# Long convolutions with one fold operation less, the own back transform between pieces 13 and 14, and the last expert rows summed on TensorE

## The chip, the cores and the metric

The kernel runs on the 8 cores of one Trainium2 chip, as one program on each core, without traffic between the cores. The metric is the device time of the slowest core in microseconds. Times of before: 993.99 us median of three runs (993.72 to 994.99).

## What is computed

One encoder layer on a sequence of 512 tokens with 2048 channels. Each core returns 64 tokens. Cut to the parts that the change touches:

```python
def fft_long_conv(u, kf, d):
    L = u.shape[1]
    uf = jnp.fft.rfft(u, n=2 * L, axis=1)
    y = jnp.fft.irfft(uf * kf[None], n=2 * L, axis=1)[:, :L]
    return y + u * d.astype(jnp.float32)

def hyena(hy, conv_w, conv_b, kf, hy_bias):
    u = short_conv(hy, conv_w, conv_b).astype(jnp.float32)
    v, x1, x2 = jnp.split(u, HY_ORDER + 1, axis=-1)
    gates = (x1, x2)
    z = v
    for o in range(HY_ORDER):
        z = gates[o] * fft_long_conv(z, kf[:, o], hy_bias[o])
    return z.astype(hy.dtype)

# reference(), the layer
mix = group_rms_norm(jnp.concatenate([attn, hyo], -1), mix_norm_g[l]) @ w_out[l]
h = layer_norm(alpha * h + mix, ln1_g[l], ln1_b[l])
ffn = peer(h, ...)          # 8 heads x 16 picked experts per token
h = layer_norm(alpha * h + ffn, ln2_g[l], ln2_b[l])

# peer(), for the picked experts e_ with gates g_
a = jnp.einsum('tkd,td->tk', U[e_], h_).astype(jnp.float32)
w = (g_ * jax.nn.gelu(a, approximate=False)).astype(V.dtype)
return jnp.einsum('tk,tkd->td', w, V[e_])
```

The convolutions run over 1024 channels; the other 1024 of the mixed row come from attention.

## The kernel before

The program has three stages: an opening (filters of the convolutions), a projection stage (weights of the input projection), and `mixing_and_experts_stage`, in which the whole change lies. In that stage each engine has its own list of instructions, written out by hand, and waits on semaphores of the others.

**Long convolutions** (`LongConvs`). The channels are cut into 4 column units of 256, the frequencies of a unit into 2 pieces; with 2 convolutions this makes 16 pieces (m = 0 to 15). A piece on TensorE is 8 matmuls (L1301): 4 on the even tokens (real and imaginary part), 4 on the odd ones. ScalarE copies the even half out of PSUM (`keep_even`, L1320), VectorE makes even + odd and even - odd in PSUM (`fold`, L1326 and L1327), and multiplies with the filter's spectrum (L1338, L1339, L1340, L1344). GpSimd combines the products to the output spectrum Y (L1359, L1366, L1367); for piece 15 VectorE does that itself. After two pieces of the first convolution comes a back transform of 16 matmuls (`back`, L1312), which VectorE gates (`gate`, L1351) into the input of the second convolution. `STEPS` is TensorE's order, `READS` VectorE's. Four sets of two PSUM banks go round over the steps: `bank_free` makes a step wait for the reader of the step four before it.

**Mixing** (`Mixing`). Each core needs the second convolution for its own 64 tokens alone: `Mixing.back(c)`, c = 0 and 1, 16 matmuls of 32 rows (L1418). VectorE gates and squares the result (`gate`, L1433, L1436), ScalarE takes the root, VectorE normalises (L1449, L1451), TensorE turns it (`turn`, L1456), VectorE weighs it (L1467), and eight `product`s (L1494, 4 matmuls each) with the rows of w_out follow: 0 to 3 on c = 0, 4 to 7 on c = 1. `attention` (L1478) puts the attention's part into the same banks. The second norm, the query projection (L1667, weights wq loaded by SyncE) and the picks of the experts follow; the first pick starts the gathers.

**Experts** (`Experts`). For each of 64 picks (`PICKS`) one indirect DMA of GpSimd fetches 128 rows (64 tokens, two halves of the heads) of U and V, 16 KB each, into one of 7 places. VectorE takes the dot product with h1 (`dot`, L1923), ScalarE makes GELU times gate (L1947, L1950), and VectorE adds weight times V row to `expert_sums` (`add`, L1973), whose count frees the place for a later gather. The last 4 picks come apart: their U rows early (`last_dot`), their V rows last, the very last in four quarters of 512 columns. `fold` on TensorE adds the two 64-row halves of the sums with a fold matrix; two of the last V rows go straight through TensorE with the weight in the fold matrix (`pair_weights`, L2008), VectorE adds the other two (`add_last`, L1980, L1988). The last norm (`vector_norm`) and the store end the program. `keep_clock` (L271) issues matmuls on ones whose result nobody reads.

SyncE's list loads spectra, w_out rows and the 16 blocks wq, each behind a wait: w_out row 7 and wq 9 behind `u_ready` of piece 15, wq 0 and 2 behind the first own back transform, wq 10 and 11 behind the last product, wq 1 and 3 behind the second own back transform.

## Time and profile before

| | us |
|---|---|
| median of 3 runs | 993.99 |
| lowest, highest run | 993.72, 994.99 |
| the profiled execution | 994.78 |
| its span on the slowest core (core 1) | 993.2 |
| spans of the eight cores | 977.5 to 993.2 |
| long convolutions, core 1 | 434.7 to 529 |
| mixing, second norm, queries, core 1 | 529 to 578 |
| gathers of the experts, core 1 | 578 to 978 |
| after the last row has landed, core 1 | 978 to 993.2 |

The span runs from the first to the last instruction on a core; 1.6 us of the profiled execution lie outside it. All times in the rows are us from the span's start on core 1. A float32 matmul shows up as two records in the rows of TensorE, so that a group of four matmuls is x8. The number in front of an engine's letters is the start, the one behind it the duration; for merged rows the duration is that of the whole run of instructions, and the last matmul's drain is in it, so that start to start is the better measure of a group. In square brackets stands the idle time before the row and what ended it.

### The profile page before, as it was taken

The numbers are of one execution on the slowest core, as the hardware profiler recorded it, in microseconds if no ns is written. First come the engines' busy times: TensorE is split into PE (matmuls) and PEld (weight loads), VectorE is DVE, ScalarE is ACT, GpSimd is POOL, SyncE is SP. The second block draws the span as 40 slices with busy tenths as digits, with TensorE's granted clock in tenths as the row PEclk, the third lists the DMA queues.
The fourth block names the chain that finished last, engine by engine and source line by source line (L and its number), as shares of the span: only waits on it lengthen the run. The fifth ranks groups of instructions, "written<-read, shape, count | busy, mean of one in ns | idle before, by whom it ended". The sixth has DMA issues, their size and how long they took to land.

```text
span 993.2 us, 9843 instructions; the slowest of 8 cores (977.5 to 993.2 us)
## 1 busy us (share of the span) xinstructions
PE 559.7 (56%) x2860; PEld 443.1 (45%) x2860; DVE 671.1 (68%) x964; ACT 262.1 (26%) x490; POOL 231.9 (23%) x180
## 2 busy tenths in 40 slices
PE   4888879999999999999996990000000000000004
PEld 3677669888787777778882660000000000000001
DVE  4688855455446355739785346897789778977866
ACT  1577634434334335421010131210011001100000
POOL 2266540000000000007752011341114121415410
PEclk9899989999999999999997995555555555555556
DMA  8645436744453435549539869999999999999994
GB/s 208 147 129 157 168 141 205 215 143 155 127 169 123 133 127 170 170 170 317 192 129 324 317 201 329 337 344 337 349 342 336 343 344 337 338 349 345 338 342 161
DMA packets 40969, 238.55 MB, mean 240 GB/s; under 512 B 5449, under 2 KB 10889, under 8 KB 28628
## 3 DMA queue, kind: packets, MB, share of 16 engines
q0 software_dynamic: 9968, 134.22, 39.3%
q1 hardware_dynamic: 30948, 103.70, 32.9%
q8 instruction: 24, 0.39, 0.2%
q14 instruction: 29, 0.24, 0.1%
HBM read 227.95 MB, written 9.96 MB: 240 GB/s over the span
## 4 chain that ended last, share of the span: by engine, by line
DMA 31%; PE 10%; DVE 9%; issue 5%; POOL 0%; DVEq 0%; ACT 0%; POOLq 0%; ACTq 0%
DMA expert_pair_work<-peer_uv,picks 14%; DMA expert_pair_w_out<-peer_uv,picks 7%; DMA expert_pair_v<-peer_uv,picks 5%; DMA expert_pair_x<-peer_uv,picks 5%; DVE expert_sums L1973 3%; PE mixing_acc L1301 2%; PE mixing_acc L1312 2%; PE mixing_acc L1494 1%; PE mixing_acc L1667 1%; DVE products L1340 1%; DVE imaginary_part L1338 1%; DVE mixing_acc L1326 1%; DVE mixing_acc L1327 1%; DVE mixing_acc L1339 1%; PE mixing_acc L271 0%
## 5 line engine op out<-in xcount | busy, mean ns | idle before, releaser
L271 PE MATMUL mixing_acc<-ones_sb 128*128 128x128 f32 x62 | 9.2, 301 | 323.6 <-DVE expert_sums L1973 323.6
L271 PEld LDWEIGHTS mixing_acc<-ones_sb 128*128 128x128 f32 x62 | 8.2, 209 | 325.0 <-issue 325.0
L922 PE MATMUL in_acc<-h0T_split,in_w_split 128*128 128x512 f32 (+1 forms) x320 | 121.9, 381 | 7.6 <-DVE in_w_split L146 5.0
L146 DVE TENSOR_TENSOR in_w_split<-raw_weights,in_w_split 128x1024 fp32r<-128x1024 f32 x86 | 101.6, 1221 | 34.4 <-ACT in_w_split L140 34.3
L924 PE MATMUL in_acc<-h0T_split,in_w_split 128*128 128x512 f32 (+1 forms) x320 | 121.5, 380 | 0.0
L923 PE MATMUL in_acc<-h0T_split,in_w_split 128*128 128x512 f32 (+1 forms) x320 | 121.3, 379 | 0.0
L140 ACT ACTIVATE in_w_split<-raw_weights 128x1024 fp32r<-128x1024 f32 x88 | 89.0, 1052 | 29.6 <-DMA raw_weights<-w_in 27.3
L1359 POOL TENSOR_TENSOR products<-products,imaginary_part 128x512 f32<-128x512 f32 x15 | 19.1, 1272 | 321.9 <-DVE products L1340 321.9
L1923 DVE SCALAR_TENSOR_TENSOR expert_pair_work<-expert_pair_work,h 128x2048 f32<-128x2048 f32 x27 | 61.9, 2292 | 36.3 <-DMA expert_pair_work<-peer_uv,picks 36.2
L1947 ACT ACTIVATE expert_weights<-expert_dots 128x1 f32<-128x1 f32 x60 | 12.2, 203 | 274.4 <-DVE expert_pair_work L1923 127.4
L922 PEld LDWEIGHTS in_acc<-h0T_split,in_w_split 128*128 128x128 f32 x320 | 61.7, 193 | 20.3 <-issue 9.7
L547 PE MATMUL filter_spectrum_acc<-taps_sum_difference,filter_dft 128*128 128x256 f32 x256 | 63.6, 398 | 7.6 <-DVE spectrum_piece L647 7.6
L923 PEld LDWEIGHTS in_acc<-h0T_split,in_w_split 128*128 128x128 f32 x320 | 61.7, 193 | 10.2
L924 PEld LDWEIGHTS in_acc<-h0T_split,in_w_split 128*128 128x128 f32 x320 | 61.6, 192 | 10.2
L1881 POOL DMA_INDIRECT expert_pair_work<-peer_uv,picks x27 | 36.6, 1357 | 123.1 <-DVE expert_sums L1973 122.0
L1973 DVE SCALAR_TENSOR_TENSOR expert_sums<-expert_pair_work,expert_weights,expert_sums 128x2048 f32<-128x2048 f32 x27 | 63.4, 2348 | 0.7 <-ACT expert_weights L1950 0.7
L1071 DVE TENSOR_TENSOR edges<-edge_taps,in_acc 128x7 f32<-128x7 f32 x16 | 2.6, 164 | 87.1 <-ACT conv L1168 87.1
L1301 PE MATMUL mixing_acc<-v_tok,dft 128*128 128x256 f32 x256 | 57.8, 387 | 1.1 <-PEq L795 1.1
L547 PEld LDWEIGHTS filter_spectrum_acc<-taps_sum_difference,filter_dft 128*128 128x128 f32 x256 | 49.2, 198 | 17.3 <-issue 10.7
L1301 PEld LDWEIGHTS mixing_acc<-v_tok,dft 128*128 128x128 f32 x256 | 49.7, 194 | 8.4 <-issue 1.3
L1923 DVE SCALAR_TENSOR_TENSOR expert_pair_w_out<-expert_pair_w_out,h 128x2048 f32<-128x2048 f32 x16 | 36.6, 2290 | 17.2 <-DMA expert_pair_w_out<-peer_uv,picks 17.2
L1881 POOL DMA_INDIRECT expert_pair_w_out<-peer_uv,picks x16 | 24.4, 1525 | 66.0 <-DVE expert_sums L1973 65.5
(311 smaller groups left out, 1225.4 us busy)
## 6 DMA issues: line engine op xcount, KB each, us to landing
raw_weights<-w_in SPq DMA_DIRECT2D x88, 512.0 KB, 5.5
spectra<-spectrum_piece SPq DMA_DIRECT2D x16, 512.0 KB, 3.0
filter_spectrum<-spectra SPq DMA_DIRECT2D x16, 512.0 KB, 5.5
h<-x SPq DMA_DIRECT2D x4, 1024.0 KB, 12.3
w_out_rows<-w_out SPq DMA_DIRECT2D x4, 1024.0 KB, 7.6
wq_in_Y<-peer_wq SPq DMA_DIRECT2D x4, 1024.0 KB, 11.0
wq_in_w_out<-peer_wq SPq DMA_DIRECT2D x4, 1024.0 KB, 16.2
w_pairs<-f_w SPq DMA_DIRECT2D x8, 256.0 KB, 7.2
```

The lines of the kernel that those rows point to most:

```text
L140: act.activation(self.part(i, 0), self.raw[:, i % RAW, :], ACT.Copy).then_inc(self.hi_ready, 1)
L146: engine.tensor_tensor(self.part(i, 1), self.raw[:, i % RAW, :], self.part(i, 0).bitcast(F32), ALU.subtract).then_inc(self.lo_ready[i % 2], 1)
L547: mm = pe.matmul(piece_ps[:, i % 2, par, part * UNIT:(part + 1) * UNIT], dft[:, 2 * par + x, at:at + P], sums[:, u % 2, part, 2 * par + x, :],
L922: pe.matmul(out, hi, xs[:, 0, k, 0:cols], start=k == 0, stop=False)
L923: pe.matmul(out, hi, xs[:, 1, k, 0:cols], start=False, stop=False)
L924: mm = pe.matmul(out, lo, xs[:, 0, k, 0:cols], start=False, stop=k == KC - 1)
L1301: mm = pe.matmul(out[:, q, :], self.dft[:, 2 * par + x, part * 2 * P + j * P:part * 2 * P + (j + 1) * P], self.z_tok[:, 2 * par + x, self. ...
L1312: mm = pe.matmul(out[:, b, :], self.idft[:, f, b * P:(b + 1) * P], self.Y[:, c, f % 2, f // 2, b // 2, :], start=f == 0, stop=f == 3)
L1359: engine.tensor_tensor(im, im, self.im_part[:, m % 4, :, :], ALU.add).then_inc(self.im_ready, 1)
L1881: pool.indirect_dma_start(self.place(n).rearrange("p x c -> p (x c)"), None, a["peer_uv"], bass.IndirectOffsetOnAxis(self.routing.picks[:, ...
L1923: return dve.scalar_tensor_tensor(row, row, 1.0, self.h1[:, :], ALU.mult, ALU.mult, accum_out=self.dots[:, n:n + 1]).then_inc(self.dotted, 1)
L1973: dve.scalar_tensor_tensor(sums, self.place(n)[:, 1, :], self.weights[:, n:n + 1], sums, ALU.mult, ALU.add).then_inc(self.summed, 1)
```

## The change

In `LongConvs` the piece is cut in two. The even half goes into the banks' first half as before. ScalarE keeps twice the even half (`scale=2.0`). The odd half is then added by TensorE onto the even one in PSUM (`start` only on the first matmul of the piece), so that the sum stands there without VectorE, and VectorE makes the difference as 2 x even - sum: one `fold` operation instead of two. The odd half of piece m waits for ScalarE's copy of piece m (`even_kept`); on TensorE it stands behind the even half of the next piece. `own` back transform 0 moves between pieces 13 and 14 on TensorE, and VectorE gates, normalises and weighs it between pieces 14 and 15; `BACK_BANKS` changes with it. `product(0)` moves ahead of `back(1)`.

In `Experts` there is one `expert_sums` for picks 0 to 55 (with alpha/2 of h1), folded by TensorE as soon as it is done. The V rows of picks 56 to 59 and of the last four go through TensorE, 4 matmuls each, with weights that ScalarE (56 to 59) or VectorE (last four, one operation) puts into fold matrices. The dummies ahead of the fold are 6 instead of 4, and 4 more stand ahead of each of picks 56 to 59. Groups of four matmuls go over the quarters in the order 0, 2, 1, 3, so that the two 64-row halves of the output alternate. `vector_norm` waits for two and four quarters instead of three and four.

```diff
-    STEPS += [("piece", 12), ("piece", 13), ("piece", 14), ("piece", 15), ("own", 0)]
+    STEPS += [("piece", 12), ("piece", 13), ("own", 0), ("piece", 14), ("piece", 15)]
...
+    def half_piece(self, pe, m, par):
...
+        if par == 0:
...
+        else:
+
+            pe.wait_ge(self.even_kept, m + 1)
+        for part in range(2):
             for x in range(2):
-                mm = pe.matmul(out[:, q, :], self.dft[:, 2 * par + x, part * 2 * P + j * P:part * 2 * P + (j + 1) * P],
-                               self.z_tok[:, 2 * par + x, self.cols(c)], start=x == 0, stop=x == 1)
-        mm.then_inc(self.u_ready, 1)
+                mm = pe.matmul(out[:, part, :], self.dft[:, 2 * par + x, part * 2 * P + j * P:part * 2 * P + (j + 1) * P],
+                               self.z_tok[:, 2 * par + x, self.cols(c)], start=par == 0 and part == 0 and x == 0,
+                               stop=x == 1, skip_group_check=True)
+        mm.then_inc(self.u_ready if par else self.even_ready, 1)
+
+    def tensor(self, pe, own_back):
+
+        last = None
+        for step, (kind, i) in enumerate(self.STEPS):
+            if kind == "piece":
+                self.bank_free(pe, step)
+                self.half_piece(pe, i, 0)
+            if last is not None:
+                self.half_piece(pe, last, 1)
+            last = i if kind == "piece" else None
+            if kind != "piece":
+                self.bank_free(pe, step)
+                (self.back if kind == "back" else own_back)(pe, i)
+        self.half_piece(pe, last, 1)
...
         dve.wait_ge(self.even_kept, m + 1)
-        dve.tensor_tensor(plus, even, minus, ALU.add)
-        dve.tensor_tensor(minus, even, minus, ALU.subtract).then_inc(self.folded, 1)
+        dve.wait_ge(self.u_ready, m + 1)
+        dve.tensor_tensor(minus, even, plus, ALU.subtract).then_inc(self.folded, 1)
...
     def fold(self, pe):
 
         fold = self.consts["fold"][:, 0:OWN]
...
+        pe.wait_ge(self.summed, self.LATE - 1)
+        keep_clock(pe, self.acc[:, 0, :], self.consts["ones"], 6)
+        pe.wait_ge(self.summed, self.LATE)
+        for q in self.QUARTERS:
+            pe.matmul(self.result(q), fold, self.out[:, q * 512:(q + 1) * 512], start=True, stop=False)
+        for n in range(self.LATE, self.PAIRS):
+            keep_clock(pe, self.acc[:, 0, :], self.consts["ones"], 4)
+            pe.wait_ge(self.pairs_ready, n - self.LATE + 1)
+            for q in self.QUARTERS:
+                self.add_on_tensor(pe, self.place(n)[:, 1, :], n - self.LATE, q)
+        pe.wait_ge(self.last_pairs_ready, 1)
+        for x in range(3):
+            pe.wait_ge(self.v_landed[x], 16)
+            for q in self.QUARTERS:
+                self.add_on_tensor(pe, self.last_v(x), self.PAIRS - self.LATE + x, q)
+        for q in self.QUARTERS:
+            pe.wait_ge(self.quarter_landed[q], 16)
+            self.add_on_tensor(pe, self.last_v(3), self.PAIRS - self.LATE + 3, q, last=True).then_inc(self.folded, 1)
...
-            dve.wait_ge(self.folded, 3 + x)
+            dve.wait_ge(self.folded, 2 * x + 2)
...
             mixing.turn(pe, 0)
+            mixing.product(pe, 0)
             mixing.back(pe, 1)
-            for k in range(3):
+            for k in (1, 2):
                 mixing.product(pe, k)
...
             mixing.gate(dve, link, 0)
+            convs.multiply(dve, 14)
+            mixing.normalise(dve, link, 0)
+            convs.multiply(dve, 15)
+            mixing.weigh(dve, 0)
             dve.wait_ge(convs.y_ready, 2 * LongConvs.NP - 1)
             convs.combine(dve, 2 * LongConvs.NP - 1)
-            mixing.normalise(dve, link, 0)
-            mixing.weigh(dve, 0)
             mixing.gate(dve, link, 1)
...
             for n in range(Experts.LATE + 1, Experts.PAIRS):
                 experts.dot(dve, n)
-                experts.add(dve, n - 1)
-            experts.add(dve, Experts.PAIRS - 1)
-            experts.add_last(dve)
             experts.vector_norm(dve, link)
```

**TensorE, from back transform 3 to the first products, before.** A name left of the arrow is what is written. `v_tok` is the input of the convolutions, `output_spectrum` is Y, `own_gated` the own tokens after the gate; a row of 32x256 is an own back transform, a row of 64x512 in L1494 a product with a row of w_out.

```order
L1312 MATMUL mixing_acc<-output_spectrum,idft 128x256 x16
L1301 MATMUL mixing_acc<-v_tok,dft 128x256 x32
L1418 MATMUL mixing_acc<-output_spectrum,idft 32x256 x16
L1478 MATMUL mixing_acc<-attn_out_halves,fold_sb 64x512 x4
L1456 MATMUL mixing_acc<-ident_sb,own_gated 128x128 x2
L1418 MATMUL mixing_acc<-output_spectrum,idft 32x256 x16
L1494 MATMUL mixing_acc<-w_out_rows,mix 64x512 x12
L1456 MATMUL mixing_acc<-ident_sb,own_gated 128x128 x2
```

The same place after the change:

```order
L1333 MATMUL mixing_acc<-output_spectrum,idft 128x256 x16
L1306 MATMUL mixing_acc<-v_tok,dft 128x256 x16
L1440 MATMUL mixing_acc<-output_spectrum,idft 32x256 x16
L1306 MATMUL mixing_acc<-v_tok,dft 128x256 x16
L1500 MATMUL mixing_acc<-attn_out_halves,fold_sb 64x512 x4
L1478 MATMUL mixing_acc<-ident_sb,own_gated 128x128 x2
L1516 MATMUL mixing_acc<-w_out_rows,mix 64x512 x4
L1440 MATMUL mixing_acc<-output_spectrum,idft 32x256 x16
L1516 MATMUL mixing_acc<-w_out_rows,mix 64x512 x8
L1478 MATMUL mixing_acc<-ident_sb,own_gated 128x128 x2
```

The first own back transform now splits the last four pieces, and product 0 stands ahead of the second one.

**VectorE, from the end of piece 15's multiplication on, before.** `products` and `own_rms` are what their names say; `mix` is the input of the products.

```order
L1344 TENSOR_TENSOR products<-products,mixing_acc 128x512
L1433 TENSOR_TENSOR own_gated<-mixing_acc,x_rows 128x256
L1436 SCALAR_TENSOR_TENSOR own_squares,own_square_sums<-own_gated 128x128 x2
L1359 TENSOR_TENSOR products<-products,imaginary_part 128x512
L1366 TENSOR_TENSOR output_spectrum<-products 128x2x256
L1367 TENSOR_TENSOR output_spectrum<-products 128x2x256
L1449 RECIPROCAL own_rms<-own_rms 128x2
L1451 TENSOR_TENSOR own_gated<-own_gated,own_rms 128x256
```

After the change, from the end of piece 14's multiplication to the last combine:

```order
L1366 TENSOR_TENSOR products<-products,mixing_acc 128x512
L1471 RECIPROCAL own_rms<-own_rms 128x2
L1473 TENSOR_TENSOR own_gated<-own_gated,own_rms 128x256
L1349 TENSOR_TENSOR mixing_acc<-input_even,mixing_acc 128x512
L1360 TENSOR_TENSOR imaginary_part<-mixing_acc,filter_spectrum 128x512
L1361 TENSOR_TENSOR mixing_acc<-mixing_acc,filter_spectrum 128x2x256
L1362 TENSOR_TENSOR products<-mixing_acc,filter_spectrum 128x1024
L1366 TENSOR_TENSOR products<-products,mixing_acc 128x512
L1489 TENSOR_TENSOR mix<-mixing_acc,group_gain 128x2x2x32 x2
L1381 TENSOR_TENSOR products<-products,imaginary_part 128x512
L1388 TENSOR_TENSOR output_spectrum<-products 128x2x256
L1389 TENSOR_TENSOR output_spectrum<-products 128x2x256
```

The own tokens' normalisation now lies ahead of piece 15, and the weighing ahead of the combine that the second own back transform waits for. The second of the two subtract/add operations of a piece is gone.

**TensorE at the end of the program, before.** The names `expert_pair_x`, `_work`, `_v` and `_w_out` are the places of the picked rows, `ones_sb` marks the dummies.

```order
L271 MATMUL mixing_acc<-ones_sb 128x128 x4
L2003 MATMUL mixing_acc<-expert_sums,fold_sb 64x512 x4
L2008 MATMUL mixing_acc<-expert_pair_x_4143,expert_pair_weights 64x512 x4
L2008 MATMUL mixing_acc<-expert_pair_work_4144,expert_pair_weights 64x512 x4
L2013 MATMUL mixing_acc<-expert_sums,fold_sb 64x512 x4
L242 MATMUL mixing_acc<-norm_half_meanvar,half_fold 128x2
```

After the change:

```order
L2014 MATMUL mixing_acc<-expert_sums,fold_sb 64x512 x4
L271 MATMUL mixing_acc<-ones_sb 128x128 x4
L2005 MATMUL mixing_acc<-expert_pair_work_4146,expert_pair_weights 64x512 x4
L271 MATMUL mixing_acc<-ones_sb 128x128 x4
L2005 MATMUL mixing_acc<-expert_pair_v,expert_pair_weights 64x512 x4
L271 MATMUL mixing_acc<-ones_sb 128x128 x4
L2005 MATMUL mixing_acc<-expert_pair_w_out_4148,expert_pair_weights 64x512 x4
L271 MATMUL mixing_acc<-ones_sb 128x128 x4
L2005 MATMUL mixing_acc<-expert_pair_w_out_4149,expert_pair_weights 64x512 x4
L2005 MATMUL mixing_acc<-expert_pair_x_4143,expert_pair_weights 64x512 x8
L2005 MATMUL mixing_acc<-expert_pair_work_4144,expert_pair_weights 64x512 x8
L242 MATMUL mixing_acc<-norm_half_meanvar,half_fold 128x2
```

The sum's own fold is far ahead of the end, and eight rows of V follow it, four of them pick by pick, four in a run.

## Rows read from the trace of the kernel before

**Rows 1.** Busy time by stretch: span, PE, PEld, DVE, ACT, POOL, clock, DMA share, GB/s.

```profile
570.00:575.00 5.00, 5.00 (x70) 4.06 (x68) 4.10 (x23) 4.02 (x6) 0.00 (x0) 1.00 0.02 5
...
600.00:977.00 377.00, 9.64 (x30) 5.61 (x32) 303.13 (x308) 41.41 (x137) 101.31 (x67) 0.50 0.99 343
```

**Rows 2.** Timeline of GpSimd: the first gather.

```profile
577.95 1.11 POOL L1881 DMA_INDIRECT expert_pair_x<-peer_uv,picks  x1 [49.87 <-DVE picks L1791]
```

**Rows 3.** Timeline of TensorE, 500 to 547: start, duration, line, operands.

```profile
506.15 13.98 PE L1301 MATMUL mixing_acc<-v_tok,dft 128*128 128x256 f32 x64
520.05 1.93 PE L1418 MATMUL mixing_acc<-output_spectrum,idft 128*32 128x256 f32 x32
521.92 1.94 PE L1478 MATMUL mixing_acc<-attn_out_halves,fold_sb 128*64 128x512 f32 x8
533.14 0.66 PE L1456 MATMUL mixing_acc<-ident_sb,own_gated 128*128 128x128 f32 x2 [9.29 <-DVE own_gated L1451]
533.73 3.64 PE L1418 MATMUL mixing_acc<-output_spectrum,idft 128*32 128x256 f32 x32
537.30 5.65 PE L1494 MATMUL mixing_acc<-w_out_rows,mix 128*64 128x512 f32 x24
...
545.01 1.89 PE L1494 MATMUL mixing_acc<-more_w_out_rows,mix 128*64 128x512 f32 x8
```

**Rows 4.** Timeline of VectorE, pieces 12 to 15 and the own tokens.

```profile
510.62 0.70 DVE L1326 TENSOR_TENSOR mixing_acc<-input_even,mixing_acc 128x512 f32<-128x512 f32 x1 [3.08 <-ACT input_even L1320]
511.22 0.69 DVE L1327 TENSOR_TENSOR mixing_acc<-input_even,mixing_acc 128x512 f32<-128x512 f32 x1
...
529.27 0.42 DVE L1433 TENSOR_TENSOR own_gated<-mixing_acc,x_rows 128x256 f32<-128x256 f32 x1
...
531.71 0.68 DVE L1367 TENSOR_TENSOR output_spectrum<-products 128x512 f32<-128x512 f32 x1
...
539.32 0.43 DVE L1451 TENSOR_TENSOR own_gated<-own_gated,own_rms 128x256 f32<-128x256 f32 x1
```

**Rows 5.** Windows of one us, columns as in rows 1.

```profile
527.00:528.00 1.00, 0.00 (x0) 0.00 (x0) 1.00 (x2) 0.00 (x0) 1.00 (x1) 0.83 0.86 299
...
537.00:538.00 1.00, 1.00 (x6) 0.29 (x4) 0.42 (x1) 0.00 (x0) 0.00 (x0) 0.55 1.02 352
...
977.00:978.00 1.00, 1.00 (x4) 0.29 (x2) 0.89 (x1) 0.00 (x0) 0.00 (x0) 0.50 0.10 41
978.00:979.00 1.00, 1.00 (x6) 0.30 (x3) 0.94 (x2) 0.00 (x0) 0.00 (x0) 0.89 0.00 0
```

**Rows 6.** Timeline of VectorE, the end.

```profile
968.40 2.29 DVE L1923 SCALAR_TENSOR_TENSOR expert_pair_w_out<-expert_pair_w_out,h 128x2048 f32<-128x2048 f32 x1 [1.51 <-DMA expert_pair_w_out<-peer_uv,picks]
...
970.62 4.82 DVE L1973 SCALAR_TENSOR_TENSOR expert_sums<-expert_pair_w_out,expert_weights,expert_sums 128x2048 f32<-128x2048 f32 x2
...
983.20 1.29 DVE L233 BATCH_NORM_STATS2 norm_stats<-mixing_acc 128x6 f32<-128x512 f32 x2 [2.40 <-PE mixing_acc L2013]
```

**Rows 7.** Timeline of TensorE, the end.

```profile
973.11 3.69 PE L2003 MATMUL mixing_acc<-expert_sums,fold_sb 128*64 128x512 f32 x8 [4.03 <-DVE expert_sums L1973]
976.55 2.75 PE L2008 MATMUL mixing_acc<-expert_pair_x,expert_pair_weights 128*64 128x512 f32 x8
979.10 1.94 PE L2008 MATMUL mixing_acc<-expert_pair_work,expert_pair_weights 128*64 128x512 f32 x8
980.82 1.94 PE L2013 MATMUL mixing_acc<-expert_sums,fold_sb 128*64 128x512 f32 x8
```

**Rows 8.** Timeline of ScalarE: the copy of piece 12's even half.

```profile
509.92 0.60 ACT L1320 ACTIVATE input_even<-mixing_acc 128x512 f32<-128x512 f32 x1 [9.76 <-PE mixing_acc L1301]
```

**Rows 9.** Timeline of GpSimd: the first operation of the combine of piece 14.

```profile
524.05 1.27 POOL L1359 TENSOR_TENSOR products<-products,imaginary_part 128x512 f32<-128x512 f32 x1 [0.66 <-DVE products L1340]
```

**Rows 10.** Timeline of TensorE: the query matmuls on the last loaded block.

```profile
577.26 1.90 PE L1667 MATMUL mixing_acc<-w_out_rows_dft,h_turned 128*64 128x256 f32 x16
```

**Rows 11.** Timeline of GpSimd: the gather of the third of the last four V rows.

```profile
936.82 2.24 POOL L1903 DMA_INDIRECT expert_pair_work<-peer_uv,last_pick_rows  x1 [2.24 <-DVE expert_sums L1973]
```

**Rows 12.** Tile `expert_pair_work`, 920 to 994: issue to landing of its seven gathers.

```profile
DMA to landing us min/median/max: 32.2/33.8/38.9
```

93 lines of the change are left out of this document (31 added, 62 removed).

## The prediction

> **What bounds the kernel now.** I read the spans of the cores first, then the busy time by stretch, then the chain of waits and the timelines of single engines where a stretch is not bound by the DMA. Three stretches of the slowest core matter.
>
> From 600 to 977 the gathers have the DMA engines busy to 0.99 at 343 GB/s while VectorE is busy 303 of 377 us [rows 1]. Nothing on VectorE or TensorE makes this stretch shorter: it ends a fixed time after it began, with the bytes. What moves it is the first gather, at 577.95, which waited for the first picks of VectorE [rows 2]. Ahead of it the DMA engines are nearly idle: share 0.02 from 570 to 575 [rows 1]. So the first gather hangs on compute, and whatever the chain before 578 gains should go one to one through to the end of the data.
>
> In the long convolutions TensorE is the bound as long as it has work: four pieces and two own products follow each other without an idle time from 506.15 to 523.86 [rows 3]. VectorE is late at the end alone: piece 12 starts at 510.62 and the fourth piece ends at 529.27 [rows 4], 4.66 us for each, where TensorE needs 13.98 / 4 = 3.5. TensorE then idles 9.29 us until VectorE has normalised [rows 3].
>
> At the end the data are there before the sums: the DMA share is 0.10 from 977 to 978 and 0.00 after [rows 5], but VectorE still adds picks 58 and 59 until 975.4, and two rows after them, and TensorE's last fold ends at 980.82 + 1.94 = 982.8 [rows 6, 7].
>
> **The change, convolutions.** One operation of 0.60 (510.62 to 511.22, start to start [rows 4]) goes from each piece: VectorE needs 4.06 instead of 4.66. Sixteen times 0.60 is 9.6 us, but hardly any of it lies on the path, since TensorE's matmuls are the same in number and it is the bound. A half piece is 1.73 (13.98 / 8). After the third back transform ends at 506.2, TensorE does even 12, even 13, odd 12 (until 511.4), odd 13 (513.1), own transform 0 (1.87, 515.0), even 14, even 15, odd 14, odd 15 (521.9). VectorE can start piece 12 at 511.6: it no longer waits for ScalarE's 0.60 behind the whole piece [rows 8], but for one more half. Four pieces of 4.06 end at 527.8 if nothing lies between them. Between them lie now the gate and squares of c = 0, 1.0, and the normalisation, 0.7 (532.4 to TensorE's 533.14, [rows 3, 4]): 529.5. Then the weighing, 0.5 (an estimate from the gate of the same 128x256, 0.42 [rows 4]), 530.1, and the combine of piece 15, three operations of 0.6 to 0.7, 532.2, where it ended at 532.4 before [rows 4]. So the saving of VectorE pays for the own tokens' work that now stands ahead, and the combine ends when it did.
>
> The added wait, odd half on ScalarE's copy: queued behind it are all later matmuls. The copy of 0.60 lies behind one other half of 1.73, so it is hidden with 0.9 to spare; only the opening pieces come near, where the copy also waits for VectorE's fold two pieces before, and where I allow 0.3 once. GpSimd's combine is three operations of 1.27 with 0.66 of idle time ahead of it [rows 9], some 4.0 in all; at VectorE's new pace of 4.06 the combines touch, but the back transforms wait for TensorE anyway.
>
> SyncE: `u_ready` 16 comes 1.7 later (521.9 for 520.05), so w_out 7 and wq 9 start 1.7 later; own transform 0 is done by then, wq 0 and 2 go right behind. The weights had all landed by 570 [rows 1], the matmuls on the last block (wq 7) begin at 577.26 [rows 10] and come 3.3 earlier, 574.0 (below), so there is 4 us of cover for this.
>
> **The gain in the middle** comes from the order behind: product 0 starts at 530.2 instead of behind the second own back transform. The clock was at its half level (1.2 GHz) when the first turn began at 533.14: it fell at 527.7, 3.8 after TensorE fell idle at 523.86, and rose at 537.9, 4.8 after it started again [rows 3, 5]. Now TensorE has 0.3 us of turning near 525.5 and no more until 530.2; I take the half level there, and a rise 4.9 later, 535.1. A group of four 64-row matmuls takes 3.44 at the half level and 1.72 at full (2.4 GHz), start to start [rows 7]; the own transform 3.57 and 1.87 [rows 3]. Product 0: 530.2 to 533.6. Own transform 1: 1.5 us at the half level do 42% of it, the rest takes 1.1, 536.2. Products 1 and 2 at full clock 3.44: 539.6. The own tokens of c = 1 were normalised 2.4 after the transform's end (537.37 to 539.75 [rows 3, 4]), now 538.6, before TensorE comes for them. Before, the third product ended at 542.95 [rows 3]. That is **3.3 us less**, and everything behind (the last turn, five products, second norm, queries, picks) is the same and moves with it: first gather at 574.6. Bounds: if the clock does not fall in the gap, product 0, transform and products end near 537.6, 5.3 less; if it rises 2 us later than taken, 1 us of that is lost: 2.3 less.
>
> **The end.** VectorE's adds of picks 56 to 59 (two of them 4.82 [rows 6]), of one whole row and of four quarters go. The dots don't move against the data: the last waits for the DMA until 968.40 [rows 6]. In before's times it ends at 970.7; GELU, gate and the added fold matrix on ScalarE (64 columns) are three operations each below the 0.60 of 512 columns, 1.2 with the waits: TensorE starts pick 59 at 971.9. Then follow rows 0, 1, 2 and the four quarters, four groups more. The data are there: row 2 was issued at 936.82 and landed 38.9 later at the most, 975.7 [rows 11, 12]; the quarters by 978 [rows 5]. Five groups at full clock are 8.6: 980.5 instead of 982.8. The clock is open: its rise came 5.1 after the burst began at 973.11 (978.2 [rows 5, 7]). Now bursts of pick groups and dummies precede, one each 6 us, so it may be up or down at 971.9. Down for 4.9 costs 2.45: 982.95. I take the middle, 981.7, 1.1 gained. Behind it, both statistics of the norm came after the last fold: 982.8 to 984.5 [rows 6, 7]. Now the first needs two quarters of the output and runs beside the others; the last ends 1.1 after TensorE: **0.6 less**. The end gains 1.7, between 0.5 and 2.9.
>
> The order 0, 2, 1, 3 lets the two 64-row halves alternate. The product at 545.01, which alternates, is as long as the group at 979.10, which doesn't: 1.89 and 1.94 [rows 3, 7]. So I price the order at nothing. The Trainium skill, TensorEngine Tiling (Array Packing), Tiling Modes, says that tiles of 64 columns are independent and can run matmuls in parallel; by it the alternation would halve a group, which these two rows do not bear out.
>
> **Sum.** 994.78 of the profiled execution - 3.3 - 1.7 = 989.8; against the median, 0.8 lower, 993.99 - 5.0 = **989.0**.
>
> **Rivals.**
> (a) The clock stays up across the short gap, in the middle: 5.3 instead of 3.3, 987.0; with the end at its best, 985.8. For it: only 0.3 us of turning are needed to break the idle time. Against: the idle stretches of 2 and 4 us are together longer than the 3.8 after which it fell.
> (b) Alternating halves overlap in the new groups alone: the groups take 0.9, and the last quarter, landed by 978, is the bound; the fold ends near 978.7, 3.0 better than my middle: 986.0. The two rows above speak against it.
> (c) The middle gain does not reach the end: weights come late, or the gathers of eight cores share a bandwidth that their start doesn't move. Only the end remains: 993.99 - 1.7 = 992.3. For it: the rate of 343 GB/s at a share of 0.99 [rows 1] has no slack. Against: the idle DMA ahead of the first gather.
> (d) TensorE is the bound at the end with its clock down: 1.2 lost of the 1.7, 990.3.
> (e) Slower: the odd half does stall on ScalarE's copy. The chain is even half, copy of 0.60 [rows 8], about 0.24 of signals, odd half; exposed whole in each of 16 pieces it is 13.4 us on TensorE, the bound: 989.0 + 13.4 = 1002.4. It decides from 0.31 us per piece on (5.0 / 16). Against it stands the half piece of 1.73 put between. A milder one: the clock stays down in the whole last run, five groups of 3.44 end at 989.1, 7.4 later than I take: 996.4. Against: it rose within 5.1 of steady work.
> (f) The odd half's sum in PSUM does not save the operation's time, as the remaining one waits longer: then VectorE ends 2.4 later, and the middle gains 0.9 or so: 991.4.
>
> **Chances.** Forecast 0.60 (its own range 987.5 to 990.8), (a) 0.10, (b) 0.04, (c) 0.09, (d) 0.07, (e) 0.06 with its milder form, (f) 0.04. A measurement of this kernel can tell about 0.2%, 2.0 us, from no change. Faster than 992.0: all but (c) and (e), less a hundredth of (f) that falls short, 0.84; within: 0.10; slower: 0.06. The range reaches from (a) at its best to just short of (c): 985.8 to 992.0.
>
> **What would show it.** TensorE without idle time of more than 0.3 between 435 and 521; VectorE's pieces at 4.0 to 4.1; the combine of piece 15 ending within 0.5 of 532.2; product 0 starting near 530.2 and products 1 and 2 ending 3 us earlier than 542.95; the first gather near 574.6; the DMA share falling to nothing 3.3 us earlier; groups of 1.72 behind the last dot, and the last fold 4 to 5 us before 982.8. Wrong would make it: idle time on TensorE ahead of odd halves, a DMA end that has not moved, or groups of 3.44 through rows 0 to 2.

## The result, and the profile after

| | before | after |
|---|---|---|
| median of 26 runs each | 994.01 | 988.70 |
| lowest | 990.56 | 986.88 |
| the profiled execution | 994.78 | 992.0 |
| its span, slowest core | 993.2 (core 1) | 989.2 (core 2) |
| spans of the eight cores, median | 984.25 | 982.50 |

The ratio of after to before is 0.9956, 95% interval 0.9944 to 0.9967: 4.4 us less, between 3.3 and 5.6. Both kernels have a few executions in which one die or both run slower, up to 1041 us; the medians, 5.3 apart, include them and the ratio does not. The forecast of 989.0 stands 0.3 above the median, and its 5.0 less lies between the two readings.

The cores begin the convolutions at different times (422.9 to 437.1 us in nearly all of the runs here) and their gathers take 382 to 391 us, so a whole span says little of some 3 us in one stage. I therefore cut each core's timeline in three and show the median or mean over the eight cores of one profiled execution. **M** goes from the first matmul of the convolutions to the first gather, **G** from there to the start of the last dot, **T** from there to the end of the span.

| us | before | after | difference |
|---|---|---|---|
| end of the last combine, from the start of M (median) | 97.63 | 97.12 | -0.5 |
| start of own back transform 1 | 98.97 | 98.92 | 0.0 |
| start of the second turn | 108.01 | 104.69 | -3.3 |
| M, to the first gather | 143.07 | 139.75 | -3.3 |
| G (mean) | 388.58 | 388.98 | +0.4 |
| last dot to the last fold's end (mean) | 14.60 | 13.80 | -0.8 |
| from there to the end of the span (mean) | 10.06 | 9.26 | -0.8 |

M - 3.3, G + 0.4 and T - 1.6 make -4.5, near the measured ratio. In before, three cores start the convolutions at full clock (M 141.0) and five at the half level (M 143.1); in after all eight start at the half level, so the medians compare like with like. The means give 2.6 for M and -3.8 in all, so one profile of each kernel fixes the sum to some 0.7 and no better.

Windows of the kernel after, core 2, columns as in rows 1; they answer to that group:

```profile
434.00:521.00 87.00, 86.72 (x415) 74.72 (x416) 59.47 (x95) 11.13 (x18) 51.38 (x41) 0.98 0.60 206
...
566.00:571.00 5.00, 4.53 (x64) 3.58 (x62) 4.10 (x23) 4.02 (x5) 0.00 (x0) 1.00 0.98 406
571.00:574.00 3.00, 3.00 (x32) 2.40 (x30) 2.38 (x10) 0.05 (x1) 0.03 (x1) 1.00 0.12 52
600.00:974.00 374.00, 25.91 (x102) 13.47 (x104) 292.29 (x302) 42.79 (x141) 98.31 (x66) 0.53 0.99 342
```

TensorE is busy 86.72 of 87 us of the convolutions: the added waits on ScalarE's copy cost nothing on this core. The gathers run at the old share (0.99) and rate (342 for 343 GB/s). But look at the second row: the DMA still has a share of 0.98 until 571, where it had 0.02 ahead of the first gather in before. The last weights wq now arrive when the matmuls on them could begin, and partly later.

TensorE, core 2, the middle (rows 3 of before). The convolutions begin at 434.23 here and at 434.7 there, so the rows stand almost one to one:

```profile
505.39 7.07 PE L1306 MATMUL mixing_acc<-v_tok,dft 128*128 128x256 f32 x32
512.39 1.93 PE L1440 MATMUL mixing_acc<-output_spectrum,idft 128*32 128x256 f32 x32
514.25 7.17 PE L1306 MATMUL mixing_acc<-v_tok,dft 128*128 128x256 f32 x32
...
525.15 0.41 PE L1478 MATMUL mixing_acc<-ident_sb,own_gated 128*128 128x128 f32 x2 [1.85 <-DVE own_gated L1473]
529.71 3.68 PE L1516 MATMUL mixing_acc<-w_out_rows,mix 128*64 128x512 f32 x8 [4.16 <-DVE mix L1489]
533.33 2.08 PE L1440 MATMUL mixing_acc<-output_spectrum,idft 128*32 128x256 f32 x32
535.33 3.65 PE L1516 MATMUL mixing_acc<-w_out_rows,mix 128*64 128x512 f32 x16
538.92 0.44 PE L1478 MATMUL mixing_acc<-ident_sb,own_gated 128*128 128x128 f32 x2
```

The 9.29 us of idle time are now 1.85 and 4.16 with a turn between. Product 0 takes 3.68, a group at the half clock level; the own transform takes 2.08, nearly the full level's 1.93; two products at full level 3.65. The clock itself, in one-us windows of the same core:

```profile
526.00:527.00 1.00, 0.00 (x0) 0.00 (x0) 1.00 (x2) 0.00 (x0) 1.00 (x2) 0.92 0.83 266
...
528.00:529.00 1.00, 0.00 (x0) 0.00 (x0) 0.90 (x3) 0.00 (x0) 0.00 (x0) 0.50 0.99 305
...
532.00:533.00 1.00, 1.00 (x4) 0.00 (x0) 0.00 (x0) 0.00 (x0) 0.00 (x0) 0.50 0.99 336
533.00:534.00 1.00, 1.00 (x14) 0.39 (x16) 0.00 (x0) 0.00 (x0) 0.00 (x0) 0.67 1.01 385
```

It fell at 526.8, inside the second gap, and rose at 533.7.

VectorE, core 2 (rows 4):

```profile
510.84 0.69 DVE L1349 TENSOR_TENSOR mixing_acc<-input_even,mixing_acc 128x512 f32<-128x512 f32 x1 [4.27 <-PE mixing_acc L1306]
...
514.90 0.69 DVE L1349 TENSOR_TENSOR mixing_acc<-input_even,mixing_acc 128x512 f32<-128x512 f32 x1
...
530.84 0.68 DVE L1389 TENSOR_TENSOR output_spectrum<-products 128x512 f32<-128x512 f32 x1
...
537.35 0.43 DVE L1473 TENSOR_TENSOR own_gated<-own_gated,own_rms 128x256 f32<-128x256 f32 x1
```

A piece takes 4.06 from start to start. The combine ends at 531.5 (532.4 before), and the second own tokens are ready at 537.8, well ahead of the turn at 538.92, which TensorE alone now sets.

The first gather on GpSimd, core 2 (rows 2), 3.98 earlier on the cores' own clocks, of which 0.5 is the earlier start of the convolutions; then three steps of the chain of waits that leads to it (start, duration, what):

```profile
573.97 1.11 POOL L1898 DMA_INDIRECT expert_pair_x<-peer_uv,picks  x1 [46.50 <-DVE picks L1813]
```

```profile
555.19 7.06 PE mixing_acc L1689 x64
...
564.00 0.65 PE mixing_acc L1711 x4
...
572.89 0.18 DVE picks L1813
```

It goes through the first four blocks of wq (`wq_in_Y`) alone, and then through VectorE's selection. The later blocks are beside it. There TensorE does wait for a load, where no core of before did; core 2 and core 6:

```profile
570.49 3.67 PE L1689 MATMUL mixing_acc<-more_w_out_rows,h_turned 128*64 128x256 f32 x32 [0.47 <-DMA more_w_out_rows<-peer_wq]
```

```profile
569.72 3.67 PE L1689 MATMUL mixing_acc<-more_w_out_rows,h_turned 128*64 128x256 f32 x32 [2.52 <-DMA more_w_out_rows<-peer_wq]
```

Five of the eight cores wait so, 0.47 to 2.52 us, and all eight have an M of 139.74 to 139.81.

An odd half waits for the copy in the opening of the convolutions alone, and on two cores of eight, 0.19 on core 0 and 0.38 on core 3:

```profile
434.48 11.89 PE L1306 MATMUL mixing_acc<-v_tok,dft 128*128 128x256 f32 x54 [0.19 <-ACT input_even L1341]
```

```profile
435.34 4.99 PE L1306 MATMUL mixing_acc<-v_tok,dft 128*128 128x256 f32 x22 [0.38 <-ACT input_even L1341]
```

The end, core 2: VectorE's last dot and the two statistics (rows 6), TensorE's groups (rows 7) and the clock (rows 5):

```profile
964.82 2.29 DVE L1940 SCALAR_TENSOR_TENSOR expert_pair_w_out<-expert_pair_w_out,h 128x2048 f32<-128x2048 f32 x1 [3.78 <-DMA expert_pair_w_out<-peer_uv,picks]
...
979.22 0.70 DVE L233 BATCH_NORM_STATS2 norm_stats<-mixing_acc 128x6 f32<-128x512 f32 x1 [12.11 <-PE mixing_acc L2005]
980.08 0.70 DVE L233 BATCH_NORM_STATS2 norm_stats<-mixing_acc 128x6 f32<-128x512 f32 x1 [0.16 <-PE mixing_acc L2005]
```

```profile
964.17 1.16 PE L271 MATMUL mixing_acc<-ones_sb 128*128 128x128 f32 x8
968.38 3.68 PE L2005 MATMUL mixing_acc<-expert_pair_w_out,expert_pair_weights 128*64 128x512 f32 x8 [3.06 <-ACT expert_pair_weights L1971]
971.82 4.70 PE L2005 MATMUL mixing_acc<-expert_pair_x,expert_pair_weights 128*64 128x512 f32 x16
976.34 3.62 PE L2005 MATMUL mixing_acc<-expert_pair_work,expert_pair_weights 128*64 128x512 f32 x16
```

```profile
972.00:973.00 1.00, 1.00 (x6) 0.36 (x4) 0.00 (x0) 0.00 (x0) 0.00 (x0) 0.50 1.03 418
...
974.00:975.00 1.00, 1.00 (x6) 0.31 (x4) 0.00 (x0) 0.00 (x0) 0.00 (x0) 1.00 0.23 90
```

The burst of dummies ends at 965.3, TensorE is idle for 3.06, and the group of pick 59 runs at the half level: 3.44 from start to start. The DMA engines are done near 974.2, TensorE at 979.96. This is the slowest of the eight cores here. The best one needs 12.41 from the last dot to the end of the last fold, this one 15.14.

The clock is not the only thing that spreads them. On cores 0, 2 and 4 it is at the half level in a part of the last five groups. On cores 3, 5, 6 and 7 it is at the full level from pick 59 on, and there TensorE waits for the last V rows, 0.60 to 1.14. Core 6:

```profile
971.25 3.65 PE L2005 MATMUL mixing_acc<-expert_pair_work,expert_pair_weights 128*64 128x512 f32 x16 [1.14 <-DMA expert_pair_work<-peer_uv,last_pick_rows]
```

### The profile page after: what moved, and what is told of

Read it like the earlier page. It is cut to its first block, busy times and chain, and to the rows that moved or that the text cites. A ratio compares the mean times of both kernels' runs of the same rounds, so it can differ in the third digit from the quotient of the medians.

```text
span 989.2 us, 9998 instructions; the slowest of 8 cores (975.6 to 989.2 us)
## 1 busy us (share of the span) xinstructions
PE 574.0 (58%) x2936; PEld 450.5 (46%) x2936; DVE 648.3 (66%) x938; ACT 261.3 (26%) x493; POOL 229.8 (23%) x180
## 4 chain that ended last, share of the span: by engine, by line
DMA 32%; PE 13%; DVE 6%; issue 4%; ACT 0%; DVEq 0%; POOL 0%; ACTq 0%; POOLq 0%
DMA expert_pair_work<-peer_uv,picks 15%; DMA expert_pair_w_out<-peer_uv,picks 7%; DMA expert_pair_x<-peer_uv,picks 6%; PE mixing_acc L1306 6%; DMA expert_pair_v<-peer_uv,picks 3%; PE mixing_acc L1333 3%; DVE expert_sums L1995 3%; PE mixing_acc L1516 2%; PE mixing_acc L2005 1%; PE mixing_acc L1689 1%; PE mixing_acc L271 0%; PE mixing_acc L1440 0%; DVE expert_pair_w_out L1940 0%; DVE products L1362 0%; PE mixing_acc L1711 0%
## 5 line engine op out<-in xcount | busy, mean ns | idle before, releaser
L271 PE MATMUL mixing_acc<-ones_sb 128*128 128x128 f32 x98 | 14.7, 301 | 293.3 <-DVE expert_sums L1995 293.3
L271 PEld LDWEIGHTS mixing_acc<-ones_sb 128*128 128x128 f32 x98 | 12.9, 208 | 298.6 <-issue 298.6
L140 ACT ACTIVATE in_w_split<-raw_weights 128x1024 fp32r<-128x1024 f32 x88 | 88.9, 1052 | 24.8 <-DMA raw_weights<-w_in 22.5
L1995 DVE SCALAR_TENSOR_TENSOR expert_sums<-expert_pair_work,expert_weights,expert_sums 128x2048 f32<-128x2048 f32 x26 | 61.0, 2348 | 0.7 <-ACT expert_weights L1966 0.7
L1168 ACT ACTIVATE conv<-in_acc,tap_bias,taps 128x512 f32<-128x512 f32 x16 | 12.4, 777 | 104.7 <-PE in_acc L924 104.7
```

The costliest lines, as they stand in the source:

```text
L140: act.activation(self.part(i, 0), self.raw[:, i % RAW, :], ACT.Copy).then_inc(self.hi_ready, 1)
L271: pe.matmul(bank[:, 0:P], ones[:, :], ones[:, :], start=True, stop=True)
L1995: dve.scalar_tensor_tensor(sums, self.place(n)[:, 1, :], self.weights[:, n:n + 1], sums, ALU.mult, ALU.add).then_inc(self.summed, 1)
```

## The experiments

Each was read like the table above: M, its parts, and T. The first four ran on one chip, on which before had a median of 993.63. A run with one time has no interval.

**The cut alone, e1.** After's `LongConvs` in the kernel before, with before's order:

```diff
+    def half_piece(self, pe, m, par):
...
-        dve.tensor_tensor(plus, even, minus, ALU.add)
-        dve.tensor_tensor(minus, even, minus, ALU.subtract).then_inc(self.folded, 1)
+        dve.tensor_tensor(minus, even, plus, ALU.subtract).then_inc(self.folded, 1)
```

> The kernel before with the cut piece alone: odd half added in PSUM by TensorE, one fold operation, steps and mixing in the old order, old end. I read M, the time from the first matmul of the convolutions to the first gather on each core: 143.1 before on the five cores whose clock was at its half level at the start (141.0 on the other three), 139.75 after on all eight. My theory: TensorE is the bound, so of 16 x 0.60 only what the four last pieces give behind the third back transform counts, 4 x 0.60 less about 1.0 for the later start of piece 12: M = 141.7, 1.4 less. Rival A: TensorE bounds it all and nothing is gained, M = 143.1. Rival B: the cut alone is the whole gain of the middle, M = 139.8. T, from the start of the last dot product to the end of the span, stays at 24.7.

Measured: one time of 989.24. On the five cores that start at the half level the combine ends at 95.7, 1.95 before that of before, and M is 140.6, **2.5 less**. On the three that start at full clock M is 140.1 to 140.4 for 141.0, only 0.7 less. TensorE, core 3:

```profile
524.92 0.66 PE L1479 MATMUL mixing_acc<-ident_sb,own_gated 128*128 128x128 f32 x2 [7.87 <-DVE own_gated L1474]
525.51 3.26 PE L1441 MATMUL mixing_acc<-output_spectrum,idft 128*32 128x256 f32 x32
```

The idle time ahead of the turn is still 7.87 and the own transform still mostly at the half level. The cut took VectorE's lateness in the last four pieces off, most of 4 x 0.60, and on the half-level cores the path followed, with 0.5 more behind. The operation is saved in full, so rival (f) falls. T is 24.14 in the mean, with the old end, where before has 24.66.

**The order alone, e5.** After, with whole pieces and both fold operations on VectorE:

```diff
-            convs.tensor(pe, mixing.back)
+            for step, (kind, i) in enumerate(LongConvs.STEPS):
+                convs.bank_free(pe, step)
+                {"piece": convs.piece, "back": convs.back, "own": mixing.back}[kind](pe, i)
```

> The changed kernel with whole pieces and two fold operations as before, but the own back transform between pieces 13 and 14 and product 0 ahead. My theory: VectorE is 2.4 later over four pieces and starts them about 1.0 earlier, so product 0 starts 1.4 later and M = 141.1. Rival: the order alone makes the gain, M = 139.75. Rival: the cut is worth all 9.6 us of the operations removed, M = 149. T as in the changed kernel, 23.1.

Measured: one time of 991.61. The combine ends at 98.92 on the five cores that start at the half level, 1.3 **later** than in before, M is 142.0 to 142.3 on four of them, **1.0 less**, and 140.9 on the fifth. TensorE, core 3:

```profile
523.19 0.41 PE L1456 MATMUL mixing_acc<-ident_sb,own_gated 128*128 128x128 f32 x2 [2.66 <-DVE own_gated L1451]
528.36 3.68 PE L1494 MATMUL mixing_acc<-w_out_rows,mix 128*64 128x512 f32 x8 [4.76 <-DVE mix L1467]
```

Own tokens' work ahead of the combine costs 1.3, and what stands behind the combine is 2.3 shorter (M less combine 43.2 for 45.4). Whether the two parts add depends on the cores. M by the clock at which the convolutions start:

| us | half level | full clock |
|---|---|---|
| before | 143.1 | 141.0 |
| cut alone, e1 | 140.6 | 140.3 |
| order alone, e5 | 142.1, one core 140.9 | 140.2 |
| both, e2 | 139.75 | 137.9 |

At the half level 2.5 and 1.0 make 3.5, near the 3.3 of both. At full clock 0.7 and 0.8 make 1.5, and both together bring 3.1 here; on two such cores of later runs, with M 139.4, they bring 1.6. The two changes meet the clock's rise at different moments, so their gains don't simply add. In e1 a full-clock core (1) needs 3.57 for the own transform and 5.80 for the three products, where such a core of before (0) needs 3.46 and 5.30, start to start.

**The middle alone, e2, and the end alone, e3.** e2 is after with before's `Experts`, e3 the reverse.

```diff
+            for n in range(Experts.LATE + 1, Experts.PAIRS):
                 experts.dot(dve, n)
-                experts.add(dve, n - 1)
-            experts.add(dve, Experts.PAIRS - 1)
-            experts.add_last(dve)
```

> The changed kernel with the old end (VectorE adds the last pairs and rows). My theory: the middle is independent of the end, M = 139.75 as in the changed kernel, 3.35 less than before, and it goes through to the end of the data; T stays at 24.7 (before: 24.2 to 25.1 over the cores). Time: 994.0 - 3.4 = 990.6, ratio 0.9966. Rival: the start of the gathers does not move the end of the data, ratio 1.000, with the distance from first gather to last dot longer by 3.4 than the 388.6 of before.

> The kernel before with the new end alone. My theory: M = 143.1 or 141.0 as before, T = 23.1 in the median of the cores (21.7 to 24.4 in the changed kernel) for 24.7: time 994.0 - 1.6 = 992.4, ratio 0.9984. Rival: the end is paid in full by TensorE's clock, T = 24.7 and ratio 1.000. Rival: the end alone is the whole gain, ratio 0.9956.

Measured: e2 has a ratio of 0.9973 (0.9948 to 0.9997), 2.7 us less; M is 139.75 on five cores as in after, and 137.9 on the three that start at full clock; T is 24.4 in the mean, near before's 24.66. e3 has a ratio of 0.9993 (0.9962 to 1.0023), which alone shows no gain. Its profile does: M is before's (141.0 and 142.9), and T is 23.1 in the mean for 24.66, **1.6 less**. So the end's gain rests on the profiles, where after, e3 and e5 agree (23.06, 23.1, 23.02); its timed runs can't tell 1.6 from nothing. The three profiles with the old end scatter more (before 24.66, e2 24.4, e1 24.14), so that the gain lies between 1.1 and 1.6.

**The next runs were on two other chips**, on which most cores have TensorE at a granted clock of 0.81 in the convolutions, the mixing included, although it is busy without a gap. Cores 4 and 6 of e9, 480 to 500, columns as in rows 1:

```profile
480.00:500.00 20.00, 20.00 (x78) 16.96 (x77) 9.88 (x17) 1.19 (x2) 10.19 (x9) 0.81 0.36 129
...
480.00:500.00 20.00, 20.00 (x95) 17.60 (x94) 14.13 (x24) 1.19 (x2) 12.96 (x11) 1.00 0.30 97
```

At 0.81 the combine ends at 112 for 96 to 97, and M is some 160. Before is slow there too: 1008.78 and 1008.11. I compare cores of one kind, and what lies behind the combine (M less combine).

**Product 0 behind own transform 1 again, e4 and e4_again.**

```diff
             mixing.turn(pe, 0)
-            mixing.product(pe, 0)
             mixing.back(pe, 1)
+            mixing.product(pe, 0)
```

> The changed kernel with product 0 behind the second own back transform, as before; the rest of the change stays. My theory: the second transform starts right behind the combine of piece 15, 97.3 from the start of the convolutions on (98.9 in the changed kernel), but TensorE's clock is at its half level until 4.8 later, so transform and three products take 8.5 to 9.1 (8.5 in e1_fold_only), the turn of the second own tokens comes at 105.8 to 106.4 for 104.7, and M = 141.2 for 139.75. Rival: TensorE's order is worth nothing and the cut and the earlier transform 0 make it all, M = 139.75.

> The kernel after with product 0 back behind the second own back transform, once more, for the chip of the first run of it had longer convolutions. Theory (the order of product 0 is worth its 2 to 3 us, because without it TensorE idles until the second own back transform and runs all of it at the half clock level): own transform 1 starts 0.1 to 0.3 behind the combine at 97.3, and M is 141.9 to 142.6, 2.2 to 2.8 above the kernel after. Rival (the gain of the middle came from VectorE's saving alone): M within 0.5 of the kernel after.

Measured: times of 1006.15 and 1006.57. e4_again had four cores at full clock. Three of them have the combine at 95.95, own transform 1 at 96.1, M 140.3. With product 0 ahead, four like cores (three of e2, one of after_again) have 95.95, 97.4 and 137.9, **2.4 less**, and two (one each of after_again and e10) 139.4, 0.9 less. The fourth, with the combine at 97.6, has 142.26 against after's 139.75, 2.5 more. On the cores at 0.81 M less combine is 49.4 to 50.6, for 47.8 to 48.8 of the kernels with product 0 ahead. TensorE, core 2 of e4_again:

```profile
526.68 0.41 PE L1478 MATMUL mixing_acc<-ident_sb,own_gated 128*128 128x128 f32 x2 [1.84 <-DVE own_gated L1473]
533.20 3.64 PE L1440 MATMUL mixing_acc<-output_spectrum,idft 128*32 128x256 f32 x32 [6.11 <-DVE output_spectrum L1389]
```

6.11 idle for 4.16, and the transform runs whole at the half level. So product 0 is worth its place, 0.9 to 2.5, though it makes own transform 1 start 1.5 to 1.8 behind the combine instead of 0.15. Against the cut alone (e1: 140.1 to 140.4 and 140.6) e4_again is no better with 140.3 and worse with 142.26: the own transform between the pieces pays only with product 0 ahead of the second one.

**The clock in the middle, e9.** 14 dummies between the turn and product 0, and 10 for 4 ahead of the picks.

```diff
             mixing.turn(pe, 0)
+            keep_clock(pe, acc[:, 4, :], consts["ones"], 14)
             mixing.product(pe, 0)
...
-            keep_clock(pe, self.acc[:, 0, :], self.consts["ones"], 4)
+            keep_clock(pe, self.acc[:, 0, :], self.consts["ones"], 10)
             pe.wait_ge(self.pairs_ready, n - self.LATE + 1)
```

> The kernel after, with 14 dummy matmuls between the first turn and product 0, and 10 dummies instead of 4 ahead of each of picks 56 to 59. The two places are read apart: the middle by the time from the first matmul of the convolutions to the first gather (M), the end by what lies behind the last dot (T). Theory: the clock's level, and nothing else, keeps product 0 and the second own back transform long. Ten dummies at full level are 2.5 us, so 14 are 3.5 and fill the gap of 4.16 ahead of product 0. Product 0 then takes 1.7 instead of 3.7, own transform 1 starts as soon as the combine allows, some 97.3 to 97.5 instead of 98.9 behind the start, and M is 137.9 instead of 139.75, 1.9 less. The end: T 0.4 to 0.6 less in the mean of the cores. In all some 2.3 us less than the kernel after in this call. Rival: the clock is at its half level in the gap already and the dummies run at 0.5 each, 7 us in all, so that product 0 starts up to 3 us later: M 141 to 143. Second rival: the dummies do nothing for the clock, M stays at 139.75.

> The kernel after itself, for comparison inside this call. M 139.75 where the convolutions run at full clock, as in its first runs, T 23.1 in the mean of the cores, ratio to before 0.9956.

TensorE, core 6 of e9:

```profile
518.03 0.41 PE L1478 MATMUL mixing_acc<-ident_sb,own_gated 128*128 128x128 f32 x2 [1.85 <-DVE own_gated L1473]
518.27 3.29 PE L271 MATMUL mixing_acc<-ones_sb 128*128 128x128 f32 x28
522.60 1.94 PE L1516 MATMUL mixing_acc<-w_out_rows,mix 128*64 128x512 f32 x8 [1.03 <-DVE mix L1489]
524.55 1.93 PE L1440 MATMUL mixing_acc<-output_spectrum,idft 128*32 128x256 f32 x32
```

Product 0 and the transform at full level, and the transform 0.15 behind the combine (96.09 and 95.94). M is 136.6 on the two full-clock cores, for 137.98 and 139.38 on the like cores of after_again: 1.4 to 2.8 less. The six cores at 0.81 have M less combine 46.6, all within 0.04; the kernels without these dummies have 47.8 to 48.8 there: 1.2 to 2.2 less. The forecast for this run was 1.9. It shows the clock as the cause, since nothing but ones is multiplied in the added 3.3 us. Times: 1002.51 (ratio to before 0.9962, 0.9935 to 0.9989) beside 1006.86 for after_again (1.0059, 0.9980 to 1.0137). **e9 has the lower median of the two on this chip, but their intervals overlap by a little**; and on this chip after itself can't be told from before, so its gain in time is shown by the 26 runs above alone. T is 22.7 for 22.9 in the mean, 0.2 less where 0.4 to 0.6 was expected.

**Dummies and order at the end: e6 without the dummies ahead of the four picks, e8 with 10 for 4, e7 with the quarters 0, 1, 2, 3.**

```diff
         for n in range(self.LATE, self.PAIRS):
-            keep_clock(pe, self.acc[:, 0, :], self.consts["ones"], 4)
```

> The changed kernel without the 4 dummies ahead of each of picks 56 to 59. If the spread of T in the changed kernel (21.7 to 24.4 over the cores, with the last fold 12.4 to 15.1 after the last dot) comes from TensorE's clock at the last five groups, every core is now at the slow end: last fold 14.8 to 15.1 after the last dot, T = 24.1 to 24.4. Rival: the spread comes from the landing of the last rows, then T keeps its median of 23.1.

```diff
-            keep_clock(pe, self.acc[:, 0, :], self.consts["ones"], 4)
+            keep_clock(pe, self.acc[:, 0, :], self.consts["ones"], 10)
```

> The changed kernel with 10 dummies instead of 4 ahead of each of picks 56 to 59. If the clock's level at the last dot is what T hangs on, it is now up on all cores: last fold 12.4 after the last dot, T = 21.6 to 21.9 everywhere, 1.4 less than the changed kernel's median. Rival: the dummies themselves, 2.5 us at the full level and 5.1 at half, push the groups behind the dots, and T is above 23.1.

```diff
-            for q in self.QUARTERS:
+            for q in range(4):
```

> The changed kernel with the quarters in the order 0, 1, 2, 3 in every group but the last, so that matmuls on the same 64 rows of the output follow each other. My theory: nothing changes, a group is 1.72 at the full clock level and 3.44 at half, T = 23.1 in the median and between 21.6 and 24.4. Rival, the independent column tiles: groups in the changed kernel would gain by alternation, here they would be longer, up to 1.7 per group and 7 in T.

Measured, means over the cores: T 23.5 without dummies, 22.6 with four (e7; e4 on the same chip has 22.3), 22.5 with ten (e8), at one time each of 1006.46, 1004.48 and 1005.94. Without dummies the fold ends 14.06 to 14.9 behind the last dot on all eight cores: the clock is at its half level in a part of the last five groups on each of them. TensorE, core 4 of e6:

```profile
983.29 3.01 PE L2005 MATMUL mixing_acc<-expert_pair_w_out,expert_pair_weights 128*64 128x512 f32 x8 [2.96 <-ACT expert_pair_weights L1971]
986.02 4.33 PE L2005 MATMUL mixing_acc<-expert_pair_x,expert_pair_weights 128*64 128x512 f32 x16
```

With four dummies the clock is up from pick 59 on in five cores of eight (after) and six (e7), with ten in seven (e8). Core 0 of e8 is the eighth, where it falls in the middle of the last run:

```profile
978.71 2.50 PE L271 MATMUL mixing_acc<-ones_sb 128*128 128x128 f32 x20
983.40 2.42 PE L2005 MATMUL mixing_acc<-expert_pair_w_out,expert_pair_weights 128*64 128x512 f32 x8 [2.19 <-ACT expert_pair_weights L1971]
985.54 4.93 PE L2005 MATMUL mixing_acc<-expert_pair_x,expert_pair_weights 128*64 128x512 f32 x16
```

Yet the fold does not end at 12.4 on the other seven, as expected, but between 12.37 and 14.2. With the clock at 1.00 throughout, core 1 of e8 waits for its last V rows:

```profile
981.93 3.94 PE L2005 MATMUL mixing_acc<-expert_pair_work,expert_pair_weights 128*64 128x512 f32 x16 [1.31 <-DMA expert_pair_work<-peer_uv,last_pick_rows]
```

So neither theory of e6 holds alone. The spread of T has two causes: the clock, for which the dummies bring about 1 us in the mean, and the landing of the last rows, which no dummy moves. By the mean ten are hardly better than four.

The order of the quarters is worth nothing. TensorE, core 2 of e7, at full level without the alternation:

```profile
983.24 1.94 PE L2005 MATMUL mixing_acc<-expert_pair_w_out,expert_pair_weights 128*64 128x512 f32 x8 [1.87 <-ACT expert_pair_weights L1971]
984.98 3.65 PE L2005 MATMUL mixing_acc<-expert_pair_x,expert_pair_weights 128*64 128x512 f32 x16
```

Two groups in 3.65, as in the rows of after with it (3.62 and 3.65). The Trainium skill, TensorEngine Tiling (Array Packing), Tiling Modes, describes tiles of 64 columns as independent, able to work in parallel; these float32 groups take 1.72 to 1.75 either way, so nothing of such an overlap shows here.

**The norm's wait, e10.**

```diff
-            dve.wait_ge(self.folded, 2 * x + 2)
+            dve.wait_ge(self.folded, 3 + x)
```

> The kernel after, with the last norm waiting for three and four quarters of the output instead of two and four, one number changed. The prediction gave the earlier start of the statistics 0.6 us of its 1.7 at the end. Theory: the last statistics end 1.3 to 1.7 behind the last fold instead of 0.83, so T is 0.5 to 0.8 longer. Rival: both waits are satisfied together in practice, as at full clock a group is short: 0.83 as now, T unchanged.

VectorE, core 1 of e10: both statistics in one run behind the last groups, where after has them 0.86 apart.

```profile
988.10 1.30 DVE L233 BATCH_NORM_STATS2 norm_stats<-mixing_acc 128x6 f32<-128x512 f32 x2 [10.25 <-PE mixing_acc L2005]
```

The statistics end 1.37 behind the last fold on six cores and 0.81 on two, for 0.82; from the last fold to the end it is 9.69 in the mean for 9.26 to 9.28. So the number is worth **0.4 to 0.55**. Its one time was 1006.81.

## Why the prediction was right, and which steps failed

The time came out within the range, for the two gains that were named. That it came within 0.3 of the median is partly luck: 5.0 was forecast, the stages add up to 4.5, the ratio says 4.4 and the medians 5.3. At the end, too, 1.7 and 1.6 agree better than their parts, since a smaller gain at the fold was made up for by a larger one in the norm.

- **Where the bound lies.** The gathers kept their rate, and what the chain ahead gained went through: M -3.3, G +0.4. Rival (c) falls.
- **The combine ends when it did.** It ends 0.5 earlier. The two terms that I set against each other are e1's 1.95 less and e5's 1.3 more. The sum was right by 0.5; the sentence that hardly any of the operation's saving lies on the path misleads, for on cores that start at the half level the cut alone brings 2.5 of the 3.3, against an expectation of 1.4 set down for e1. There the order's 1.0 alone is the smaller part, and "the gain in the middle comes from the order behind" held only as long as the saved operations are counted as its payment.
- **Product 0 at the half level, then a rise 4.9 later.** It started at 529.71 for 530.2, which is the same time behind the start of the convolutions (95.5), and ran at the half level. The clock rose at 533.7, 4.0 after its start, not 4.9; on the other side product 0 took 3.62 for 3.44. The products ended at 538.9 for 539.6, 0.1 to 0.2 earlier once the start is taken off. e4 (0.9 to 2.5 lost without it) and e9 (1.2 to 2.8 more to be had) show both halves of this step. Rival (a) falls for this kernel, and e9 shows that it would have been worth what it claimed, about 2 us.
- **Odd half behind ScalarE's copy, (e).** Hidden but for 0.19 and 0.38 in the opening, on two cores; 0.3 was allowed.
- **SyncE's loads.** This step failed. I took 4 us of cover, from weights that had landed by 570 and a last block, wq 7, that would be used at 574.0. The tight block is wq 6: TensorE takes the second group of four in the order 4, 6, 5, 7, but SyncE loads 5 ahead of 6, both into `more_w_out_rows`. It came late on five cores, by up to 2.52. And the loads do not end before 570 whatever is ahead of them. Counted from the start of the convolutions, wq 9 is issued 1.9 later and the last blocks land 2 to 4 us later than in before, while they are wanted 3.3 earlier. That the one follows from the other, through a queue without room (share 0.98 from 566 to 571), is likely but was not tried. The wait took nothing from the gain, for another reason than the one given: the path to the first gather runs through the first four blocks. e9 says the same, with waits of 1.27 and 3.53 on its two full-clock cores and M 136.60 and 136.59. The later picks do need that block, but it does not account for G's +0.4: G is 388.97 in e1, where no core waits for a block, and 388.72 in e2, where three do.
- **The end.** 1.7 was forecast and 1.1 to 1.6 measured: in before and after 0.8 of 1.1 at the fold and 0.8 of 0.6 behind it, of which the wait's number gives 0.4 to 0.55 (e10). The step that failed here is "the data are there". It was read from core 1 of before, where the third of the last V rows landed 7.3 behind the last dot at the most and the quarters by 9.6. On four of the eight cores of after TensorE waits 0.60 to 1.14 for such rows, up to 10 behind the last dot; the sum had nothing for that. And I took the clock halfway between up and down for the whole run; in fact it is up on five cores and down in a part of the run on three. Rival (d) is the slowest core's case, 15.14, not the mean's; the milder (e) needs the half level through all five groups, and no core showed that.
- **The order 0, 2, 1, 3** priced at nothing: e7 bears that out, and (b) falls.

## What to carry to other kernels

Where an engine's saved operation stands on a chain of its own at the end of a stage, price it there, by the pieces in which that engine is late, and then the reordering apart; but run both together before adding them, for where the clock rises behind them their gains can be 1.5 apart and 3.1 together. When TensorE has short waits between bursts, the level of its clock decides how long the next groups take; independent work, or dummies cut to the gap, placed ahead of the group that is waited for buys about 2 us here. A landing time read from one core is that core's: look at all eight before a sum rests on it. And when a chain is shortened by 3 us, the loads that were just in time become late: ask then whether the matmul that waits for them is on the path at all.
